# Expert rows gathered four experts ahead, lists loaded four at a time, scatters six experts behind, sixteen experts unrolled

**Trace summary.** How to read it: one execution, slowest core, us unless ns; L and a number is a source line. 1 busy time by engine, 2 the same in 40 slices (tenths; PEclk the granted TensorE clock), 3 DMA queues, 4 the chain that set the end, 5 groups by cost and what they waited for, 6 DMA issues and landing times. The chain is left out here.

```text
span 1269.4 us, 16663 instructions
## 1 busy us (share of the span) xinstructions
PE 1127.1 (89%) x5833; PEld 759.5 (60%) x5833; DVE 493.5 (39%) x1134; ACT 345.1 (27%) x837; POOL 262.9 (21%) x363
## 2 busy tenths in 40 slices
PE   5799999999599999888869999549999999999955
PEld 4588888888356666666648787424444444444422
DVE  2522222222145555566645778731122112212138
ACT  2312222222134444466662221101111111111112
POOL 0100000000015642333323333321111111111113
PEclk9899999999889999999989889759999999999977
DMA  8612222222557031152020111356999999899455
GB/s 266 214 40 85 85 85 84 84 77 80 142 147 247 23 80 62 47 165 61 14 73 34 67 67 59 119 178 207 344 341 343 341 320 314 308 319 311 149 225 205
DMA packets 166385, 203.44 MB, mean 160 GB/s; under 512 B 34928, under 2 KB 135920, under 8 KB 166320
## 3 DMA queue, kind: packets, MB, share of 16 engines
q1 hardware_dynamic: 156528, 184.71, 44.6%
q0 software_dynamic: 9792, 17.88, 3.8%
HBM read 172.25 MB, written 46.02 MB: 172 GB/s over the span
## 5 line engine op out<-in xcount | busy, mean ns | idle before, releaser
L1015 PE MATMUL ps<-wgu,hgT 128*128 128x512 f32 x512 | 227.5, 598 | 1.5 <-DVE hgT L1682 1.5
L1015 PEld LDWEIGHTS ps<-wgu,hgT 128*128 128x128 f32 x512 | 95.7, 192 | 110.6 <-issue 110.6
L719 PE MATMUL ps<-w_in_sb,xT 128*128 128x512 f32 (+2 forms) x360 | 134.1, 372 | 9.5 <-DVE w_in_rest L1424 9.5
L1495 DVE TENSOR_REDUCE nmax<-ps 128x1 f32<-128x1024 f32 (+5 forms) x144 | 98.1, 723 | 99.7 <-PE ps L856 91.4
L719 PE MATMUL ps<-w_in_sb,xTl 128*128 128x512 f32 (+2 forms) x360 | 128.8, 358 | 0.0
L719 PE MATMUL ps<-w_in_rest,xT 128*128 128x512 f32 (+2 forms) x360 | 127.8, 355 | 0.0
L840 PE MATMUL ps<-hk,hq 64*128 64x512 f32 (+4 forms) x416 | 87.3, 522 | 40.1 <-ACT pr L1199 27.5
L1033 PE MATMUL ps<-wdn,hidT 128*128 128x512 f32 x256 | 115.3, 593 | 1.1 <-DVE hidT L1694 1.1
L1199 ACT ACTIVATE pr<-ps,nmax 128x1024 f32<-128x1024 f32 (+5 forms) x144 | 101.7, 712 | 29.8 <-DVE nmax L1495 28.7
L1827 POOL TENSOR_TENSOR rsum<-psums,const 128x2 f32<-128x2 f32 (+1 forms) x72 | 56.5, 785 | 229.1 <-ACT pr L1199 229.0
L1688 DVE TENSOR_TENSOR hid<-sil,ps 128x256 f32<-128x256 f32 x32 | 13.5, 422 | 206.6 <-ACT sil L1316 206.6
(11 more groups left out here) (192 smaller groups left out, 1820.4 us busy)
## 6 DMA issues: line engine op xcount, KB each, us to landing
wgu<-in_w_exp_gate SPq DMA_DIRECT2D x32, 1024.0 KB, 7.8
wgu<-in_w_exp_up SPq DMA_DIRECT2D x32, 1024.0 KB, 10.5
wdn<-in_w_exp_down SPq DMA_DIRECT2D x32, 1024.0 KB, 14.1
yy<-pair_d SPq DMA_DIRECT2D x8, 1024.0 KB, 12.1
w_in_raw<-in_w_in SPq DMA_DIRECT2D x3, 2048.0 KB, 10.4
x_in<-in_x_prompt SPq DMA_DIRECT2D x8, 512.0 KB, 3.3
w_raw<-in_w_out SPq DMA_DIRECT2D x1, 4096.0 KB, 13.3
xr<-in_x_prompt SPq DMA_DIRECT2D x8, 512.0 KB, 3.5
```

The source lines that it names most:

```text
L719: mm = pe.matmul(ps[:, bank, 0:n], x[p][:, k, :].bitcast(F32R), w[:, k, c0:c0 + n].bitcast(F32R), start=k == 0 and i == 0, stop=k == KD - ...
L1015: mm = pe.matmul(ps[:, p, :], hgT[p][:, k, :], wgu[w][:, k, :], start=k == 0, stop=k == KD - 1)
L1495: v.tensor_reduce(nmax[a.p][0:R, m:m + 1], sc, AX.X, ALU.max, negate=True).then_inc(S["max_done"], 1)
```

**Timings so far.**

| | before |
|---|---|
| median of 3 runs | 1268.67 us (1266.64 to 1272.03) |
| the profiled execution's own time | 1271.22 us |
| its span in the trace | 1269.4 us |
| TensorE busy | 1127.1 us (89%) |
| VectorE busy | 493.5 us (39%) |
| ScalarE busy | 345.1 us (27%) |
| GpSimd busy | 262.9 us (21%) |
| moved by DMA | 203.44 MB, mean 160 GB/s |

**Task.**

```python
h = layer_norm(ALPHA * x + a, ln1_g, ln1_b)
g_idx = argmax(h @ w_rg + b_rg)                     # 4 groups
top_p, top_i = top_k(softmax(e_logit[g_idx]), 2)    # 8 experts in a group
gate = g_w * top_p / sum(top_p)
hid = silu(h @ w_g[e]) * (h @ w_u[e])               # 1024 -> 256, for each expert e
y = sum over the token's two experts of gate * (hid @ w_d[e])   # 256 -> 1024
out = layer_norm(ALPHA * h + y, ln2_g, ln2_b)
```

**Change tried.** Gathered rows have four buffers instead of two, and a gather may be issued once the rows of the expert four before it are turned. A scatter is issued six places behind the gathers on GpSimd, not three. Lists lie in one tile of sixteen and are loaded four experts at a time. The loads of gate and up weights have a semaphore apart from that of the down weights, and are issued once the gate and up projection of the expert four before is done; the load of the down weights follows two experts later. The unrolled body holds sixteen experts instead of eight, so the loop behind the first body runs once instead of three times. The row buffers are filled with zeros by GpSimd near the end of the third stage, and no longer by VectorE at the start of the fourth. The first body no longer waits for the number of sweeps.

```diff
+AHEAD = 4
+OUT_LAG = 6
+TURN = 0
-TABS = 8
+TABS = 16
+PART = 4
...
-        tab = [place(m5, f"tab{s}", [P, 4], U32) for s in range(TABS)]
+        tab = place(m5, "tab", [P, TABS, 4], U32)
...
+        hg += [place(hi2, f"hg{p}", [P, D]) for p in range(2, AHEAD)]
...
+            def load_lists(q, g):
+                sweep, e = (0, 0) if isinstance(g, int) else (g // GROUPS, (g % GROUPS) * TABS)
+                if not isinstance(g, int):
+                    for p in range(2):
+                        sp.wait_ge(y_s[p], ((g - 1) * TABS + (q + 1) * PART) // 2 * 16)
+                    settle(sp)
+                sp.dma_start(tab[:, q * PART:(q + 1) * PART, :],
+                             list_d[bass.ds(sweep * P, P), bass.ds(e + q * PART, PART), :]).then_inc(tab_s[q], 16)
+            def refill(g, s):
+                e = g * TABS + s
+                sp.wait_ge(S["gu_made"], e - SLOTS + 1)
+                load_gu(s % SLOTS, (g % GROUPS) * TABS + s)
+                if isinstance(g, int) and s < SLOTS + 2:
+                    return
+                sp.wait_ge(S["dn_made"], e - 2 - SLOTS + 1)
+                load_dn((s - 2) % SLOTS, (g % GROUPS) * TABS + s - 2 if s >= 2 else ((g + 1) % GROUPS) * TABS + TABS + s - 2)
...
-            for s in range(SLOTS, TABS):
-                sp.wait_ge(S["dn_made"], s - SLOTS + 1)
-                load_expert(s % SLOTS, s)
             with sp.Fori(1, n * GROUPS) as g:
                 for s in range(TABS):
-                    e = g * TABS + s
-                    sp.wait_ge(y_s[s % 2], (e - TABS) // 2 * 16 + 16)
-                    load_list(s, g)
-                    sp.wait_ge(S["dn_made"], e - SLOTS + 1)
-                    load_expert(s % SLOTS, (g % GROUPS) * TABS + s)
+                    if s % PART == 0:
+                        load_lists(s // PART, g)
+                    refill(g, s)
...
+                if t == NT:
+                    po.wait_ge(S["op_made"], NT + 1)
+                    for k in range(AHEAD):
+                        ins = g.memset(hg[k][:], 0.0)
+                    ins.then_inc(S["hg_zero"], 1)
...
-                need(po, S["hgT_made"], 2 * (e - 1))
+                need(po, S["hgT_made"], 2 * (gr * TABS + s - AHEAD + 1))
...
-                    if not first or s >= 3:
-                        scatter(e - 3, (s - 3) % TABS)
+                    if during(s, OUT_LAG, first):
+                        scatter(gr, s - OUT_LAG)
```

More of the change, by code:

```diff
@@ L331, in build @@
         entry = [place(m3, f"entry{p}", [P, 2, 4], U32) for p in range(2)]
-        cntm = place(m3, "cntm", [P, 1])
-        over = place(m3, "over", [P, 8])
-        nover = place(m3, "nover", [P, 1])
         m4 = [region]
@@ L354, in build @@
         more = place(m5, "more", [P, 1], I32)
-        tab = [place(m5, f"tab{s}", [P, 4], U32) for s in range(TABS)]
+        cntm, over, nover = (place(m5, n, [P, w]) for n, w in (("cntm", 1), ("over", 8), ("nover", 1)))
+        tab = place(m5, "tab", [P, TABS, 4], U32)
         hi_base = (nc.sbuf_usable_end - KD * D * 4) // 64 * 64
@@ L391, in build @@
         x_in_s = [sem(f"x_in_s{p}") for p in range(2)]
-        win_s = [sem(f"win_s{c}") for c in range(len(ZC))]
         cache_s = [sem(f"cache_s{p}") for p in range(2)]
@@ L400, in build, with f_value @@
         ent_s = [sem(f"ent_s{p}") for p in range(2)]
-        w_s = [sem(f"w_s{s}") for s in range(SLOTS)]
-        tab_s = [sem(f"tab_s{s}") for s in range(TABS)]
-        hg_s = [sem(f"hg_s{p}") for p in range(2)]
+        gu_s = [sem(f"gu_s{s}") for s in range(SLOTS)]
+        dn_s = [sem(f"dn_s{s}") for s in range(SLOTS)]
+        tab_s = [sem(f"tab_s{q}") for q in range(TABS // PART)]
+        hg_s = [sem(f"hg_s{p}") for p in range(AHEAD)]
         y_s = [sem(f"y_s{p}") for p in range(2)]
-        f_in = [sem(f"f_in{p}") for p in range(NF)]
+        load_s = [sem(f"load_s{p}") for p in range(NF)]
+        win_s, f_in = load_s[:len(ZC)], load_s
+        def f_value(t):
+            return 32 if t < len(ZC) else 16
         late_s = sem("late_s")
@@ L413, in build, with used, during @@
         block = ctx.enter_context(nc.Block())
+        def used(g, s, ring, per):
+            return (g * (TABS // ring) + s // ring + 1) * per
+        def during(s, lag, first):
+            return (s >= lag or not first) and s - lag < TABS
         def settle(eng):
@@ L478, in store_late, with load_gu, load_dn, load_expert @@
                              qT[:, :, 0:R]).then_inc(late_s, 16)
[L480 to L485, removed]
+            def load_gu(s, e):
+                for c, name in ((0, "w_exp_gate"), (FE, "w_exp_up")):
+                    sp.dma_start(wgu[s][:, :, c:c + FE], a[name][0, bass.ds(e, 1)].rearrange(
+                        "a (k p) f -> p (a k) f", p=P)).then_inc(gu_s[s], 16)
+            def load_dn(s, e):
                 sp.dma_start(wdn[s][:], a["w_exp_down"][0, bass.ds(e, 1)].rearrange(
-                    "a (k p) f -> p (a k) f", p=P)).then_inc(w_s[s], 16)
+                    "a (k p) f -> p (a k) f", p=P)).then_inc(dn_s[s], 16)
+            def load_expert(e):
+                load_gu(e, e)
+                load_dn(e, e)
             sp.dma_start(const[:], a["const_table"]).then_inc(S["const_in"], 16)
@@ L597, in _ @@
             sp.dma_start(w_raw[:], a["w_out"][0].rearrange("(k p) c -> p k c", p=P)).then_inc(S["wo_in"], 16)
-            load_expert(1, 1)
+            load_expert(1)
             for j in range(2, UNITS_M):
@@ L603, in _ @@
             sp.wait_ge(S["om_done"], STEPS_M)
-            load_expert(0, 0)
+            load_expert(0)
             load_diff(2)
@@ L640, in _ @@
             sp.wait_ge(S["op_made"], NT + 1)
-            load_expert(2, 2)
+            load_expert(2)
             sp.wait_ge(ent_s[0], 32 * 5)
             sp.wait_ge(ent_s[1], 32 * 4)
[L645 to L652, removed]
@@ L653, in _ @@
-            load_expert(3, 3)
-            sp.wait_ge(S["cnt_made"], 1)
+            def load_lists(q, g):
[6 more added lines that the diff above has]
+                             list_d[bass.ds(sweep * P, P), bass.ds(e + q * PART, PART), :]).then_inc(tab_s[q], 16)
@@ new lines, in refill @@
+            def refill(g, s):
[6 more added lines that the diff above has]
+                load_dn((s - 2) % SLOTS, (g % GROUPS) * TABS + s - 2 if s >= 2 else ((g + 1) % GROUPS) * TABS + TABS + s - 2)
+            for q in range(TABS // PART):
+                load_lists(q, 0)
@@ L655, in _ @@
+            load_expert(3)
+            sp.wait_ge(S["rows_done"], NT + 1)
             for dst, name in ((g2b, "ln2_g"), (b2b, "ln2_b")):
-                sp.wait_ge(S["rows_done"], NT + 1)
                 sp.dma_start(dst[:], a[name][0].partition_broadcast(P)).then_inc(S["ln2_in"], 16)
+            for s in range(SLOTS, TABS):
+                refill(0, s)
             sp.wait_ge(S["swp_done"], 1)
             n = sp.value_load(more[0:1, 0:1], min_val=0, max_val=SWEEPS - 1) + 1
-            for s in range(SLOTS, TABS):
-                sp.wait_ge(S["dn_made"], s - SLOTS + 1)
-                load_expert(s % SLOTS, s)
@@ L663, in _ @@
             with sp.Fori(1, n * GROUPS) as g:
                 for s in range(TABS):
-                    e = g * TABS + s
-                    sp.wait_ge(y_s[s % 2], (e - TABS) // 2 * 16 + 16)
-                    load_list(s, g)
-                    sp.wait_ge(S["dn_made"], e - SLOTS + 1)
-                    load_expert(s % SLOTS, (g % GROUPS) * TABS + s)
-            sp.wait_ge(y_s[0], n * (NE // 2) * 16)
-            sp.wait_ge(y_s[1], n * (NE // 2) * 16)
+                    if s % PART == 0:
+                        load_lists(s // PART, g)
@@ L674, in _ @@
+                    refill(g, s)
+            for e in (NE - 2, NE - 1):
+                sp.wait_ge(S["dn_made"], n * NE - NE + e - SLOTS + 1)
+                load_dn(e % SLOTS, e)
+            for p in range(2):
+                sp.wait_ge(y_s[p], n * (NE // 2) * 16)
             for t in range(NT + 1):
@@ L996, in _, with rows_turned, gate_up @@
             pe.matmul(ps[:, 6, 0:NE], const[:, C_ONE:C_ONE + P], before[(NT + 1) % 2][:], start=True, stop=True).then_inc(S["cnt_made"], 1)
-            def rows_turned(e, s):
-                p = s % 2
-                pe.wait_ge(hg_s[p], (e // 2 + 1) * 16)
+            def rows_turned(g, s):
+                e = g * TABS + s
+                pe.wait_ge(hg_s[s % AHEAD], used(g, s, AHEAD, 16))
                 need(pe, S["hgT_copied"], 2 * e)
                 for k in range(KD):
-                    mm = turn(2 + k // 4, (k % 4) * P, hg[p][:, k * P:(k + 1) * P], P, P)
+                    mm = turn(2 + k // 4, (k % 4) * P, hg[s % AHEAD][:, k * P:(k + 1) * P], P, P)
                     if k % 4 == 3:
                         mm.then_inc(S["hgT_made"], 1)
-            def gate_up(e, s, g):
-                p, w = s % 2, s % SLOTS
-                pe.wait_ge(w_s[w], (g * (TABS // SLOTS) + s // SLOTS + 1) * 48)
```

(123 more changed lines are left out.)

**After the run.** The edit cost 0.75% of the run time.

The changed kernel took 1278.64 us (median of 5 runs, 1277.98 to 1280.92), against 1268.67 us: a ratio of 1.0075, 95% interval 1.0052 to 1.0098. Timed again later beside the kernel before it came to 1.0067 (1.0045 to 1.0089).

A forecast was written before the change was run, and what follows sets the result against it. TensorE was taken to bound nearly all of the expert stage, at 11.40 us a step. Unchanged steps and costs of about 1 us each for weights and fills were summed as 0 us, give or take 2: 1268.5 us, 1264.5 to 1272.5.

The forecast's parts named there:

- no change the likeliest: Whole kernel: time within 0.5% of the kernel before, given 0.85; faster by over 0.5% 0.07, slower 0.08.
- the steady steps stay as they are: Expert stage: TensorE's instructions and order stay the same, so the 32 steps cost the same, 11.40 us each.
- The rival named for a slower end: Expert steps: more gathers in flight slow transfers to 310 GB/s, step 12.2 us, end about 1291 us; slower by over 0.5% 0.08.
- The step that failed: Start of expert stage: fourth expert's weights start some 2 us sooner, beside the first gather, which may cost 1 us.
- its two costs: Ahead of the first turn: weights beside the first gather, 1 us, and GpSimd buffer fills holding up routing, about 1 us.
- The second term: Last routing: four row-buffer fills on GpSimd replace two on VectorE and may hold it up by about 1 us.
- after the last expert nothing changes: Tail behind the last expert: the change leaves it the same.
- a longer body costs nothing: Expert stage: unrolling sixteen experts, like deeper gathers and split weight loads, only lengthens a lead that nobody waits for.

**Why the prediction was wrong.**

The forecast was 1268.5 us, 1264.5 to 1272.5, with no change the likeliest; measured were 1278.64 us. About half of the loss of 8.5 to 9.5 us has a shown cause: the first gather of rows came 3.3 us later, since 3 MB of weights were now issued ahead of it, and 0.75 us came from buffer fills that held up the routing. The other half, 4.0 to 4.9 us, lies ahead of the expert stage, in instructions that the change leaves alone, and has no shown cause.

That the steady steps stay as they are was right. TensorE sets them, at 11.40 us for each expert before and after, busy throughout, with transfers at 327 GB/s against 333 GB/s; more gathers in flight slowed nothing. The rival named for a slower end, transfers that fall behind the steps, did not happen.

The step that failed is a term of the sum: the forecast saw that with four list loads instead of eight the weights of the fourth expert would start about 2 us sooner, beside the first gather, and put 1 us on it. It measured 3.3 us, and it is the main cause that the runs could place. The sum had a fault of its own as well: its two costs, of about 1 us each, had no saving beside them and make 2 us, but it was given as 0. With the two terms as they measured, 3.3 and 0.75 us, it would have come to about 1272.7 us, just above the top of the range; the rest of the miss is the half without a shown cause. The weights, 3 MB for the expert, passed from 1.35 us behind the gather to 0.66 us ahead of it, and the gather then took 8.05 us from issue to first use instead of 4.82 us, on a path on which TensorE has nothing else to do. Held until the gather had landed, they let it take 4.25 us; the first turn then came 10.96 us behind the counting of the lists instead of 14.82 us, and the kernel lost 0.41% instead of 0.67 to 0.75% (these intervals still overlap). Issued earlier in the kernel before, with nothing else changed, they stretched it to 7.46 us, and that kernel took 1271.7 us instead of 1267.8 us. The Trainium skill, in "DMA: Bandwidth & Descriptors", section "Queues, rings and completion order", says that each DMA engine goes round the queues it has work for, a packet at a time. The trace agrees in that the gather still landed while the 3 MB were under way, only later: 8.05 us against 4.25 us without them.

The second term, about 1 us for row buffers filled on GpSimd during the last routing, was right in kind and size: 0.75 us. Beside the fills of 3.65 us two small VectorE operations took 0.37 and 0.83 us instead of 0.17 and 0.22 us, and with the fills on VectorE they were back at 0.17 and 0.22 us. The Trainium skill, in "SBUF — State Buffer", section "Who interferes with whom", says that VectorE's casts and tensor_scalar operations can need a port pair that GpSimd holds for a whole instruction. The trace agrees: a cast and a tensor_scalar are the ones that grew, and the tensor_scalar ended at 829.10 us, as the fills did at 829.09 us.

The step "after the last expert nothing changes" missed by 1.4 us, 1.2 us of them in the final sums. The instructions are the same, but TensorE came back from its wait at half clock and stayed there some 2.3 us longer. That the first steps took 0.8 us less is of the same kind, 1.7 us less at half clock behind the first turn; no term of the forecast had it, and it hid part of the loss by luck. With the weights held back neither difference was left; with weights issued early in the kernel before, the tail was 58.7 us against 58.4 us. Whether the change brings the longer tail is not shown.

The step that a longer body costs nothing, as it only lengthens a lead, is in doubt. Doubling the body of the kernel before, with nothing else changed, took 1.0020 of its time (1.0001 to 1.0039), barely clear of zero, with the step unchanged. With the weights held back, the fills on VectorE and eight experts unrolled, the rest of the change measured 1.0002 (0.9989 to 1.0015); with sixteen unrolled 1.0016 (0.9999 to 1.0032) and, in an earlier measurement, 1.0023 (1.0005 to 1.0041). So the loss of 8.5 to 9.5 us is made up of 4.5 to 4.7 us from the last routing to the end (3.3 for the gather, 0.75 for routing, 1.4 in the tail, less 0.8 in the first steps) and 4.0 to 4.9 us ahead of it. By the estimate of what each kernel loses there, those with sixteen unrolled lose 2.6 to 4.9 us and those with eight -0.6 to 1.9 us. That points to the longer body, but no trace shows by what way.

**What to carry to other kernels.**

Ahead of a stage that is bound by one engine, the first transfer that this engine waits for should be issued ahead of bulk loads that nobody needs yet; a saving on one queue can turn that order around without any line about it in the diff, so compare the issue times of both queues, not the number of issues. Here that cost 3.3 us. The list of waits held no later gather, weights or lists, and the deeper lead bought nothing. Add up the terms that a forecast names: here they made 2 us and were set down as 0. Where the ratios say more than the landmarks of the profile, leave the rest open and measure each part by itself before giving it a cause.

**What was not expected of the hardware.**

The first gather, with only the gathers behind it in flight, came to use 4.19 to 4.26 us after its issue (four profiles). With 3 MB of weights issued 0.6 to 0.7 us ahead of it, it took 7.5 to 8.1 us (three profiles), and with them 1.5 to 1.6 us ahead 7.4 and 8.9 us (two profiles). With the weights issued 1.26 and 1.35 us behind it, it took 4.28 and 4.82 us. Beside the fills on GpSimd the small tensor_scalar took 0.83 us in all five profiles that have them, in place of 0.22 us, and the cast 0.31 to 0.62 us in place of 0.17 us. And in the same window, 430 to 540 us, of instructions that no kernel changes, the mean granted clock was 0.95 in one execution and 1.00 in another; over eleven profiles of such kernels the last tile's turn came between 814.74 and 826.28 us.
